# Delta rule: triangles behind the first join, taps and the next inverse's copy at other places

## The edit

The multiplication of the decayed scores by the triangle (`tri`) becomes a function of its own, `triangles`, which VectorE does behind the masked copies of the first join. `d_att` is now raised by the multiplication before it, and waited for by `triangles`. The taps of a chunk are distributed 1, 0, 1, 1, 7, 4 over the points decay, level1, level2, last, keys and out, where they were distributed 1, 1, 2, 1, 2, 1, 4, 2 over decay, level1, join1, level2, join2, last, keys and out. `start_inverse` works on one direction at a time, and for all chunks but the first it stands among the outputs of the chunk before, between the output's copy and the new state. On TensorE the three gate tiles of "decay" stand ahead of the first transposes in the first chunk, and the transposes of the keys for both directions stand ahead of those of `T` and of the values. On ScalarE the scaled keys of both directions stand ahead of the copies of the values.

```diff
--- before.py
+++ after.py
@@ -329,7 +329,7 @@
 POINT_TILES = {"decay": 3, "level1": 2, "join1": 1, "level2": 2, "join2": 1, "last": 1, "keys": 2, "values": 2, "out": 2}
 
 SHARED_POINTS = ("level1", "join1", "level2", "join2", "values")
-POINT_TAPS = {"decay": 1, "level1": 1, "join1": 2, "level2": 1, "join2": 2, "last": 1, "keys": 4, "out": 2}
+POINT_TAPS = {"decay": 1, "level1": 0, "level2": 1, "last": 1, "keys": 7, "out": 4}
 LEAD_UNITS = 8
 GATE_UNITS = 16
 
@@ -945,12 +945,15 @@
             both = chunk(l, i)
             if i:
                 first_products(l, i)
+            if i == 0:
+                fill(i, "decay")
             for d, at, X, b, ts, t in both:
                 if i:
                     pe.wait_ge(s.d_onew, at - 1)
                 pe.wait_ge(s.d_t, level_event(nl, at, 1))
                 heads(lambda n, hs: pe.transpose(X[2][:, hs], b.T[:, n, :], ident)).then_inc(s.d_u)
-            fill(i, "decay")
+            if i:
+                fill(i, "decay")
             for lv in range(1, nl):
                 for d, at, X, b, ts, t in both:
                     if lv > 1:
@@ -979,6 +982,7 @@
                 fill(i, f"join{lv}")
             for d, at, X, b, ts, t in both:
                 heads(lambda n, hs: pe.transpose(X[0][:, hs], m.qkv[:, 4 + n, ts], ident)).then_inc(s.d_ttk)
+            for d, at, X, b, ts, t in both:
                 pe.wait_ge(s.d_t, level_event(nl, at, nl))
                 heads(lambda n, hs: pe.transpose(X[1][:, hs], b.T[:, n, :], ident)).then_inc(s.d_u)
                 heads(lambda n, hs: pe.transpose(X[2][:, hs], m.qkv[:, 8 + n, ts], ident)).then_inc(s.d_ttv)
@@ -1508,6 +1512,7 @@
                 for n in range(DN_H):
                     ins = act.activation(b.kdec[:, n, :], X[0][:, n, :], ACT.Copy, scale=ekd[:, n:n + 1])
                 ins.then_inc(s.d_kd)
+            for d, at, X, b, t in both:
                 act.wait_ge(s.d_ttv, at + 1)
                 act.copy(b.vt, X[2]).then_inc(s.d_vt)
             fill(i, "last")
@@ -2139,20 +2144,24 @@
 
     def decayed_scores(l, i):
         for d, at, X, b, t in chunk(l, i):
+            dve.wait_ge(s.d_qk, at + 1)
+            dve.tensor_tensor(b.DT, X[1], b.DT, ALU.mult).then_inc(s.d_att)
+
+    def triangles(l, i):
+        for d, at, X, b, t in chunk(l, i):
             tri = mat(m, "tri_f" if d == 0 else "tri_b")
-            dve.wait_ge(s.d_qk, at + 1)
-            then(dve.tensor_tensor(b.DT, X[1], b.DT, ALU.mult))
-            dve.tensor_tensor(b.DT, b.DT, all_heads(tri), ALU.mult).then_inc(s.d_att)
-
-    def start_inverse(l, i):
-
-        for d, at, X, b, t in chunk(l, i):
-            at_block = 16 * d + 4 * t
-            w = m.blk_w[:, at_block:at_block + 4, :].unsqueeze(2).broadcast_to([P, DN_H, P // BASE, BASE])
-            mask = m.levels[:, d, 0, :].rearrange("p (q c) -> p q c", c=BASE).unsqueeze(1)
-            dve.wait_ge(s.d_t0, at + 1)
-            dve.copy_predicated(b.T.rearrange("p h (q c) -> p h q c", c=BASE),
-                                mask.broadcast_to([P, DN_H, P // BASE, BASE]), w).then_inc(s.d_t)
+            dve.wait_ge(s.d_att, at + 1)
+            dve.tensor_tensor(b.DT, b.DT, all_heads(tri), ALU.mult)
+
+    def start_inverse(l, i, d):
+
+        d, at, X, b, t = chunk(l, i)[d]
+        at_block = 16 * d + 4 * t
+        w = m.blk_w[:, at_block:at_block + 4, :].unsqueeze(2).broadcast_to([P, DN_H, P // BASE, BASE])
+        mask = m.levels[:, d, 0, :].rearrange("p (q c) -> p q c", c=BASE).unsqueeze(1)
+        dve.wait_ge(s.d_t0, at + 1)
+        dve.copy_predicated(b.T.rearrange("p h (q c) -> p h q c", c=BASE),
+                            mask.broadcast_to([P, DN_H, P // BASE, BASE]), w).then_inc(s.d_t)
 
     def delta(l, cf_tap):
         nl = len(LEVELS)
@@ -2166,8 +2175,9 @@
 
         for i in range(NT):
             both = chunk(l, i)
-            start_inverse(l, i)
             if i == 0:
+                for d in range(2):
+                    start_inverse(l, i, d)
                 decayed_keys(l, i)
             for lv in range(1, nl + 1):
                 for d, at, X, b, t in both:
@@ -2185,7 +2195,8 @@
                     for d, at, X, b, t in both:
                         dve.wait_ge(s.d_uy, level_event(nl - 1, at, lv))
                         dve.copy_predicated(b.T, all_heads(m.levels[:, d, lv, :]), X[2]).then_inc(s.d_t)
-                    conv(f"join{lv}")
+                    if lv == 1:
+                        triangles(l, i)
             for d, at, X, b, t in both:
 
                 eg = m.dsm[:, 2, t, 4 * d:4 * d + 4]
@@ -2203,6 +2214,8 @@
                     dve.tensor_copy(o, X[2]).then_inc(s.d_onew)
                 else:
                     dve.tensor_tensor(o, o, X[2], ALU.add).then_inc(s.d_onew)
+                if i < NT - 1:
+                    start_inverse(l, i + 1, d)
                 dve.wait_ge(s.d_s, at + 1)
                 dve.wait_ge(s.d_st, at + 1)
                 dve.tensor_tensor(b.St, b.St, X[0], ALU.add).then_inc(s.d_snew)
```

## The computation

```python
def gated_delta_chunked(q, k, v, g, beta):     # chunks of 64 tokens, 4 heads of 128, once forwards and once backwards
    g = jnp.cumsum(g..., axis=-1)
    decay = jnp.where(incl, jnp.exp(jnp.where(incl, diff, 0.0)), 0.0)
    k_beta = k * beta[..., None]
    lmat = jnp.where(strict, jnp.einsum('bhncd,bhnsd->bhncs', k_beta, k) * decay, 0.0)
    rhs = jnp.concatenate([v * beta[..., None], k_beta * jnp.exp(g)[..., None]], axis=-1)
    sol = lax.linalg.triangular_solve(eye + lmat, rhs, left_side=True, lower=True, unit_diagonal=True)
    value, k_cum = sol[..., :dv], sol[..., dv:]
    attn = jnp.einsum('bhncd,bhnsd->bhncs', q, k) * decay
    ...
    def step(state, inp):
        v_new = val_n - jnp.einsum('bhcd,bhde->bhce', kc_n, state)
        o_n = jnp.einsum('bhcd,bhde->bhce', qd_n, state) + jnp.einsum('bhcs,bhse->bhce', a_n, v_new)
        state = state * dl_n[..., None, None] + jnp.einsum('bhcd,bhce->bhde', kd_n, v_new)
        return state, o_n

# in hybrid_mixer, beside it: a depthwise convolution of 31 taps over 512 channels
    u = cf_val * jax.nn.sigmoid(cf_glu)
    u = depthwise_conv_centred(u, cf_conv_w) + cf_conv_b
```

## The kernel as it stood

| what | value |
|---|---|
| time, median of 3 runs | 2126.85 us (2123.06 to 2126.86) |
| the profiled execution, its own time | 2123.73 us |
| the profiled execution, its span | 2122.4 us |
| TensorE matmuls, busy | 2064.3 us (97%) |
| VectorE, busy | 1217.9 us (57%) |
| ScalarE, busy | 897.7 us (42%) |
| GpSimd, busy | 906.0 us (43%) |
| mean granted TensorE clock | 0.994 of full speed |
| chain that ended last: TensorE, VectorE, ScalarE | 79%, 12%, 6% |
| VectorE taps (line 1926), 180 | 179.6 us, 1049 ns each |

### Its profile

How to read it: one execution, slowest core, us unless ns; L and a number is a source line. 1 busy time by engine, 2 the same in 40 slices (tenths; PEclk the granted TensorE clock), 3 DMA queues, 4 the chain that set the end, 5 groups by cost and what they waited for, 6 DMA issues and landing times.

```text
span 2122.4 us, 26890 instructions
## 1 busy us (share of the span) xinstructions
PE 2064.3 (97%) x10828; PEld 1648.7 (78%) x10828; DVE 1217.9 (57%) x1863; ACT 897.7 (42%) x1506; POOL 906.0 (43%) x430
## 2 busy tenths in 40 slices
PE   9999999999999999999999999998999999999998
PEld 7888888776656688888888777787778777878787
DVE  6322223846676643222223788988865778888752
ACT  4222233423444543222233476365553366455532
POOL 4444444332113344444344464544534564444443
PEclk9999999999999999999999999999999999999999
DMA  4343233321101132333333322100123222100232
GB/s 160 111 139 99 92 98 95 123 65 46 31 21 57 64 99 90 99 99 92 97 99 90 97 81 70 60 31 31 61 89 94 86 90 70 54 27 31 70 99 79
DMA packets 46762, 169.09 MB, mean 80 GB/s; under 512 B 5296, under 2 KB 6064, under 8 KB 46384
## 3 DMA queue, kind: packets, MB, share of 16 engines
q1 hardware_dynamic: 45632, 165.07, 25.0%
q10 hardware_dynamic: 1008, 2.32, 0.3%
HBM read 165.27 MB, written 2.10 MB: 79 GB/s over the span
## 4 chain that ended last, share of the span: by engine, by line
PE 79%; DVE 12%; ACT 6%; issue 2%; POOL 1%; DMA 0%; ACTq 0%; DVEq 0%; POOLq 0%
PE ps L395 22%; PE ps L396 22%; PE ps L397 22%; DVE cu L1926 4%; PE ps L670 1%; PE ps L686 1%; PE ps L655 1%; PE ps L455 1%; ACT dl L1509 1%; PE ps L996 1%; ACT whi L1049 1%; PE ps L1007 1%; PE ps L1006 1%; PE ps L1001 1%; PE ps L576 1%
## 5 line engine op out<-in xcount | busy, mean ns | idle before, releaser
L2248 POOL TENSOR_TENSOR wlo<-raw,whi 128x1024 fp32r<-128x1024 f32 x300 | 751.6, 2511 | 853.7 <-ACT whi L1049 851.8
L395 PE MATMUL ps<-xh,whi 128*128 128x512 f32 x1568 | 634.5, 405 | 8.1 <-ACT gates L1229 6.2
L397 PE MATMUL ps<-xh,wlo 128*128 128x512 f32 x1568 | 613.7, 391 | 0.0
L396 PE MATMUL ps<-xl,whi 128*128 128x512 f32 x1568 | 613.5, 391 | 0.0
L1049 ACT CAST whi<-raw 128x1024 fp32r<-128x1024 f32 x300 | 312.3, 1043 | 170.0 <-DMA raw<-in_stream 169.9
L395 PEld LDWEIGHTS ps<-xh,whi 128*128 128x128 f32 x1568 | 295.7, 189 | 100.8 <-issue 27.9
L397 PEld LDWEIGHTS ps<-xh,wlo 128*128 128x128 f32 x1568 | 295.7, 189 | 63.4
L396 PEld LDWEIGHTS ps<-xl,whi 128*128 128x128 f32 x1568 | 296.2, 189 | 58.6 <-issue 2.9
L1926 DVE SCALAR_TENSOR_TENSOR cu<-up,lcols,cu 128x512 f32<-128x512 f32 x180 | 179.6, 1049 | 0.1
L2275 POOL TENSOR_TENSOR cu<-cu,prod 128x512 f32<-128x512 f32 x60 | 88.2, 1471 | 139.6 <-ACT prod L1313 138.4
L1098 ACT ACTIVATE sil<-sil 128x512 f32<-128x512 f32 x44 | 27.8, 632 | 279.2 <-DVE sil L1635 279.2
(11 more groups left out here) (377 smaller groups left out, 3086.6 us busy)
## 6 DMA issues: line engine op xcount, KB each, us to landing
raw<-in_stream SPq DMA_DIRECT2D x300, 512.0 KB, 3.6
w1k<-in_w SPq DMA_DIRECT2D x1, 2048.0 KB, 8.4
w1v<-in_w SPq DMA_DIRECT2D x1, 2048.0 KB, 8.1
outT<-h SPq DMA_DIRECT2D x6, 256.0 KB, 2.1
h<-in_xT SPq DMA_DIRECT2D x2, 512.0 KB, 7.6
h<-in_xT ACTq DMA_DIRECT2D x2, 512.0 KB, 7.3
outT<-h ACTq DMA_DIRECT2D x2, 256.0 KB, 3.2
mats<-in_mats ACTq DMA_DIRECT2D x1, 448.0 KB, 10.2
```

Of the source, the lines that this page charges most:

```text
L395: pe.matmul(out, wh, hi, start=first, stop=False)
L396: pe.matmul(out, wh, lo, start=False, stop=False)
L397: return pe.matmul(out, wl, hi, start=False, stop=last)
L2248: pool.tensor_tensor(m.wlo[:, slot, :], m.raw[:, slot, :], m.whi[:, slot, :].bitcast(F32), ALU.subtract).then_inc(s.wlo)
```

## On the chip

Change in run time: -1.2%.

The changed kernel takes 2100.01 us (median of 4 runs, 2098.65 to 2101.75) against 2126.86 us (4 runs, 2123.06 to 2126.87). The ratio is 0.9883, 95% interval 0.9867 to 0.9899: faster by 1.2%, or 21 to 28 us.

A forecast was written before the change was run, and what follows sets the result against it. TensorE was taken as the bound, with only its idle time to win: 2126.85 - 12.5 (second join) - 3 (inverse) + 3.2 (tail), and 1 for smaller waits, gives about 2113.5 us, range 2107 to 2122.

The forecast's parts named there:

- VectorE's path ahead of the second join: Transposes ahead of the second join: one tap and both triangles leave VectorE's path, over 4 us; nearly all of 13.4 us returns.
- The other waits: First chunks' transposes and ScalarE's reordered copies: 3 us back for the inverse, 1 us for smaller waits.
- the inverse in the first chunks: First transposes of a chunk: three gate tiles moved ahead should hide most of 3.4 us in 4 waits; 3 counted.
- all smaller waits: Waits behind ScalarE's reordered copies: 1 us gained.
- The tail: Behind the last chunk's outputs: four taps instead of two, costing 1.6 us a layer, 3.2 in all.
- The inverse among the outputs: Inverse's copy among the outputs: falls into time in which VectorE waits for ScalarE anyway; no cost counted.
- The strongest counter-case: Seven taps behind the values' differences delay the new state, about 3 us in 6 chunks; 2132 us; chance of slower 0.05.

## Afterwards

### Why the prediction was right in direction and too small

**The main cause.** A gain of 13.3 us was forecast (2113.5 us, range 2107 to 2122), and 26.9 us were measured (2100.01 us). TensorE bounds these stages, and in the chunks of the delta rule it waited for VectorE at three places and for ScalarE at one. The change removed all of these waits: a chunk takes 34.62 us instead of 37.70, the first chunk of a layer 55.02 instead of 58.43. That is 22.7 us in two layers net of a longer tail. The parts on which nearly all of it rests are the triangles moved behind the first join and the taps moved behind the values' differences and to the chunk's end. With both put back the kernel took 2124.06 us, 0.9992 of the kernel before, though the rest of the change stayed; these two parts alone, without the rest, brought it to 2114.16 us, 0.9950. With the triangles alone put back it took 2107.42 us, with the taps alone 2116.13 us.

**VectorE's path ahead of the second join.** The prediction said that one tap and two triangles less, over 4 us, would put the masked copies straight behind the join's products, and that 12.5 of 13.4 us would come back. The mechanism is right. In the changed kernel VectorE waits 1.31 us for those products, and TensorE's transposes start with no wait. The term was mis-sized: a later chunk gained 3.08 us, of which 0.49 belong to the scaled keys (with the orders on TensorE and ScalarE alone undone a chunk took 35.11 us), so this step gave 2.59 us in each of 6 chunks, 15.5 us. The listed wait of 2.23 us leaves out a slower restart behind it: the transposes took 1.24 us behind the wait and 1.03 without one, which is 0.21 of the missing 0.36 us.

**The other waits.** The prediction gave 3 us for the inverse in the first chunks and 1 us for all smaller waits. The first chunk gained 3.41 us in each layer and the keys' reordering 0.49 us in each of 6 chunks, 9.8 us where 4 were counted. This is the step that failed most. It falls into three parts. The inverse's wait in the first chunks gave 1.99 us a layer, 4.0 in all where 3 were counted (with the orders on TensorE and ScalarE alone undone the first chunk took 57.01 us). The keys gave 2.9 us where 1 was counted for all that was small. And the wait for the values' differences in the first chunks was put at nothing without a reason (kernel before, second layer):

```profile
1844.83 2.17 PE L996 MATMUL ps<-dl 128*128 128x128 f32 x16 [1.04 <-DVE dl L2195]
```

With the triangles and the taps alone moved, the first chunk took 57.02 us instead of 58.43, so this wait was worth 1.4 us a layer, 2.8 in all. Four taps, two behind each join, left the path between the first join and the differences, while the triangles came onto it; and ScalarE scales both directions' keys before it copies a value.

**The tail.** Two more taps behind the last outputs were to cost 1.6 us a layer; they cost 1.31. Right, also in its place: the convolution's sum waited 4.0 us instead of 1.4, in two waits.

**The inverse among the outputs.** It was said to fall into time in which VectorE waits for ScalarE anyway, and it does: no wait for it or for the new state is listed. The prediction did not say that the copy would not have been free at its old place any longer, behind four taps: with it put back the kernel took 2105.16 us, and TensorE waited 0.6 us for it in 6 chunks.

**The strongest counter-case** had the seven taps end late and hold up the new state. They took 4.72 us, 0.67 each (GpSimd's own tap beside them took 2.79 us instead of about 1.3, so it was GpSimd that gave way), and no wait for the state appeared.

**The sum.** With the terms as measured it is 15.5 + 9.8 - 2.6 = 22.7 us instead of 13.3. That alone would have led to 2104 us, already below the range. The other 4.2 us of the measured difference of the medians probably lie in TensorE's granted clock; this is argued from the following, and no run isolated it. In the profile of the kernel before, two chunks of the first layer took 39.67 and 38.83 us, 3.1 us more in all than two such chunks of the second layer. In this view of its stretches (busy time of PE, PEld, DVE, ACT, POOL, then the granted clock), the clock stands at 0.50, the lower of its two levels, 1.2 GHz, within 2 us of the end of one of the 2.2 us waits (at 1437.57), and the third row has the stretch behind the second such wait (at 1477.22):

```profile
1437.50:1439.50 2.00, 1.93 (x25) 1.48 (x25) 2.00 (x4) 0.00 (x0) 0.00 (x0) 0.93 0.00 0
1439.50:1442.40 2.90, 2.90 (x9) 1.86 (x10) 1.69 (x3) 2.36 (x3) 0.00 (x0) 0.50 0.02 6
...
1477.20:1481.00 3.80, 3.77 (x28) 3.22 (x29) 3.64 (x6) 0.74 (x2) 0.00 (x0) 0.61 0.00 0
```

The mean clock differs from run to run. The kernel before had mean clocks of 0.992 to 0.997 and times that broadly follow them, 2129.59 us at 0.992 and 2120.82 at 0.996. At 0.995 it took 2124.11 and 2122.66 us and the changed kernel 2100.17 and 2099.84; at 0.994 it took 2123.01 to 2129.11 us in eight runs, 2125.6 in the mean, and the changed kernel 2101.75. So at one and the same clock, as far as three digits tell it, 23 to 24 us lie between them, near the 22.7 of the sum.

### What to carry to other kernels

Where one engine is the bound and its idle time is won back, list all its waits in the stage and follow each to what the change does to it; the small ones made up 9.8 of 25.3 us here, and each that a run put back cost more than its listed idle time (0.49 us for 0.36, 0.96 for 0.6). Do not add the worth of parts: a wait taken away ahead of another one is largely handed on to it (the orders on TensorE and ScalarE and the inverse's copy together were worth 1.6 us with triangles and taps at their old places and 12.7 us with these moved). Filler work belongs where its engine waits anyway and where no instruction beside it slows it down (a tap took 0.68 us with GpSimd at rest and 1.75 beside it), and a step that was in time at its old place has to be looked at again once filler is put in front of it.

### What the runs showed of the hardware

The same tap of VectorE (two inputs in SBUF, 128x512 fp32) took 0.68 us where GpSimd rested (four in 2.74 us), and 1.75 us beside GpSimd's multiplication and the start of its split of a weight tile. Two of them took 4.53 us beside that multiplication and the whole split of 2.83 us; the second ended at 1395.72, half a microsecond behind the split's end at 1395.17. A triangle, also with two inputs in SBUF, took 2.16 us beside the split, 1.04 at its old place beside GpSimd's taps and 0.71 at its new one, where GpSimd's taps ended 0.3 us after the two had begun. The scores, whose first input lies in PSUM, took 0.68 us beside the split as elsewhere. The taps as a whole fell from 1049 to 931 ns without any change to them. It is not always VectorE that gives way. In the tail of the changed kernel a split that began at 1488.63 took 2.57 us and the tap beside it 2.90 us; the split that began at 1503.30, while VectorE went through its last fifteen taps at 0.67 us each, took 12.03 us and ended 2.2 us behind them. The Trainium skill, page "SBUF — State Buffer", section "Who interferes with whom", says that a VectorE instruction with two SBUF inputs contends with a GpSimd instruction that reads SBUF, and that one with at most one SBUF input outside the two-port modes does not. The traces agree on both sides, with 2.16 us against 0.71 and with 0.68 us in either case.

A wait of TensorE cost a nearly constant amount more than the idle time listed for it, ahead of the same kind of eight fp32 transposes: a chunk grew by 0.94 us for a wait of 0.57 (triangles put back), by 0.96 for one of 0.59 (the inverse's copy put back), and shrank by 2.59 where one of 2.23 went, which is 0.36 to 0.37 us beyond the wait each time. In all three cases the transposes took 1.24 or 1.25 us behind the wait.

In the profile of the kernel before, TensorE's granted clock fell to its lower level at the end of a wait, or within 2 us behind it, in two of the six chunks that had a wait of 2.2 us, in a stage in which it was otherwise busy. The Trainium skill, page "TensorE: Matmul & The Clock Gate", section "What's actually happening", says that the clock knows only two levels and that one and the same kernel has different numbers of matmuls at the lower one at its start from run to run. The row at 0.50 agrees with the first; of the second the runs show only that the mean clock of the kernel before varies, from 0.992 to 0.997, with times from 2129.6 to 2120.8 us.
